# Forget attention with high and low parts on 128 rows, interleaved with its own projection

## The diff under test

- The projection order is now v, forget gate, u and vg, then q and k in pairs of units (two heads a pair).
- q, k, v and the probabilities are split into high and low parts. q's parts lie stacked on 128 rows (high on one half, low on the other) against k's high part on both halves, and a second matmul takes k's low part. v's parts lie side by side as 128 weight columns; P's parts are the moving side, and the result has channels on the partitions.
- The order of pieces is head by head. One quarter of a q or k unit (`ch_part`) stands between pieces of the heads before.
- GpSimd scales P by the reciprocal of its sum ahead of the transposes; ACT and DVE write its two parts.
- The attention half of `split("m2", ...)` is gone; `fa_split` makes its two parts without transposes. The output projection begins with the gating's channels.

The core of the diff:

```diff
+    def qk_units(j):
+        for what in range(2):
+            u = U_QK2 + 2 * j + what
+            w_ahead(u + 2)
+            G.take(("ch", u), (qk_lo, ("k" if what else "q", j)))
+            for part in range(4):
+                do("ch_part", u, "n1", part)
+                if part == 3:
+                    do("qk2", j, what)
                 yield
...
+    for _ in qk_units(0):
+        step(gg, 1)
...
+    for n in range(36):
+        if n % 8 == 0 and n < 32:
+            sides = qk_units(n // 8 + 1) if n < 24 else side_work()
...
+        if n < 32:
+            do("fa_s", n)
+            do("fa_scale", n)
+        if n > 5 and n % 4 == 2:
+            do("fa_o", n // 4 - 1)
+        if 2 <= n < 34:
+            do("fa_t", n - 2)
+        if n in (26, 27, 30, 35):
+            do("fa_split", (26, 27, 30, 35).index(n))
+        step(gg)
+        if n < 28 or n in (31, 33):
+            go = next(sides) or go
...
+        def qk2(j, what):                       # ScalarE
+            u = U_QK2 + 2 * j + what
+            b, _ = BANK[("ch", u)]
+            on.wait_ge(*dense.at((u, 0)))
...
+            X, name = ((QS, "q"), (KH2, "k"))[what]
+            act(X[j % 2][0:64, 0, :], psum[b][0:64, :], ACT.Copy, qk_hi.up((name, j, 0)))
+            act(X[j % 2][64:128, 1, :], psum[b][64:128, :], ACT.Copy, qk_hi.up((name, j, 1)))
+            if what:
+                act(X[j % 2][64:128, 0, :], psum[b][0:64, :], ACT.Copy, qk_hi.up((name, j, 2)))
+                act(X[j % 2][0:64, 1, :], psum[b][64:128, :], ACT.Copy, qk_hi.up((name, j, 3)))
...
+        def qk2(j, what):                       # VectorE
...
+                k, l = KH2[j % 2], KL2[j % 2]
+                on.wait_ge(*qk_hi.at(("k", j, 3)))
+                tt(l[0:64, 0, :], top, k[0:64, 0, :].bitcast(F32), ALU.subtract, qk_lo.up(("k", j, 0)))
+                tt(l[64:128, 0, :], top, k[0:64, 0, :].bitcast(F32), ALU.subtract, qk_lo.up(("k", j, 1)))
+                tt(l[0:64, 1, :], bot, k[64:128, 1, :].bitcast(F32), ALU.subtract, qk_lo.up(("k", j, 2)))
+                tt(l[64:128, 1, :], bot, k[64:128, 1, :].bitcast(F32), ALU.subtract, qk_lo.up(("k", j)))
...
         def fa_s(n):                            # TensorE
...
-            mm(p[:, 0:nk], QK2[psl, h // 2, qb * 128:(qb + 1) * 128], QK2[psl, 4 + h // 2, 0:nk], True, False)
+            on.wait_ge(*qk_lo.at(("q", h // 2)))
+            on.wait_ge(*qk_lo.at(("k", h // 2)))
+            q = QS[j][:, i, qb * 128:(qb + 1) * 128]
+            mm(p[:, 0:nk], q, KH2[j][:, i, 0:nk], True, False)
+            mm(p[:, 0:nk], q, KL2[j][:, i, 0:nk], False, False)
...
+        def fa_o_(h):                           # TensorE
...
+            on.wait_ge(*fa_v.at(("pt", 4 * h + 3)))
+            hi, lo = (t_[:].rearrange("p k n -> p (k n)") for t_ in (PTH, PTL))
+            for k in range(4):
+                c = slice(k * 512, k * 512 + (4 - k) * 128)
+                mm(p[:, k * 128:512], VV[:, k, h, :], hi[:, c], k == 0, False, k > 0)
+                t = mm(p[:, k * 128:512], VV[:, k, h, :], lo[:, c], False, True, k > 0)
```

More of the change, by code:

```diff
@@ L46, in unit_plan @@
     plan.append(("w_in_2", range(8), [(2560, 8)], 128))
-    for c in P2_CH:
-        plan.append(("w_in_2", range(8), [c], 128))
     plan += tok2[4:]
+    for j in range(4):
+        plan.append(("w_in_2", range(8), [P2_CH[j]], 128))
+        plan.append(("w_in_2", range(8), [P2_CH[4 + j]], 128))
     for n in range(2):
-        for k in range(0, 8, 2):
+        for k in MIX_K:
             plan.append(("w_out_2", range(k, k + 2), [(n * 512, 512)], 512))
@@ L309, in program @@
                  NW=zb("nw1", [128, 512], F32, 64), VN=zb("vn1", [128, 512], F32, 66), S=zb("s1", [128, 512], F32, 124))]
-    WS = zb("ws", [128, 8, 128], F32, 104)
-    TB = zb("tb", [128, 896], F32, 108)
-    SELF = zb("self", [96, 1024], F32, 112)
[L314 to L326, removed]
+    WS = sb("ws", [128, 8, 128], F32, C0 + 3)
+    TB = sb("tb", [128, 896], F32, C0 + 7)
+    SEL = sb("sel", [96, 8, 128], BF16, C0 + 7)
+    C3 = sb("c3", [96, 512], BF16, C0 + 10.5)
+    XS2 = zb("xs2", [128, 4, 1024], F32, 48)
+    QS = [zb(f"qs{i}", [128, 2, 512], F32R, 48 + 4 * i) for i in range(2)]
+    KH2 = [zb(f"kh{i}", [128, 2, 512], F32R, 56 + 4 * i) for i in range(2)]
+    KL2 = [zb(f"kl{i}", [128, 2, 512], F32R, 64 + 4 * i) for i in range(2)]
+    VV = zb("vv", [128, 4, 8, 128], F32R, 72)
+    U2 = zb("u2", [128, 4, 512], F32, 88)
+    VG = zb("vg", [128, 4, 512], F32, 96)
+    ATT = zb("att", [128, 4, 512], F32, 104)
+    SELF = zb("self", [96, 1024], F32, 112)
+    LF = zb("lf", [8, 512], F32, 116)
+    LG = zb("lg", [8, 512], F32, 118)
+    VSQ = [zb(f"vsq{i}", [128, 512], F32, 120 + 2 * i) for i in range(2)]
+    PTH = zb("pth", [128, 5, 384], F32R, 112)
+    PTL = zb("ptl", [128, 5, 384], F32R, 118.5)
+    P2 = [zb(f"p2{i}", [128, 512], F32, 125 + 2 * i) for i in range(3)]
     XS3 = zb("xs3", [128, 4, 1024], F32, 92)
@@ L366, in program @@
     fg_p, fg_a, fg_v = mark("fg_p"), mark("fg_a"), mark("fg_v")
-    fa_p, fa_a, fa_v, fa_o = mark("fa_p"), mark("fa_a"), mark("fa_v"), mark("fa_o")
+    fa_p, fa_a, fa_v, fa_g = mark("fa_p"), mark("fa_a"), mark("fa_v"), mark("fa_g")
+    qk_hi, qk_lo, v_lo = mark("qk_hi"), mark("qk_lo"), mark("v_lo")
     gm_p, gm_a, gm_v, gm_g = mark("gm_p"), mark("gm_a"), mark("gm_v"), mark("gm_g")
@@ L376, in program @@
     in_w = lambda u: (s_w[u % NS], 16 * (u // NS + 1))
-    U_Z, U_OUT, U_V2, U_F, U_QK2, U_U2, U_OUT2, U_UP, U_DOWN = 24, 28, 36, 40, 41, 49, 57, 65, 109
+    U_Z, U_OUT, U_V2, U_F, U_U2, U_QK2, U_OUT2, U_UP, U_DOWN = 24, 28, 36, 40, 41, 49, 57, 65, 109
     USED = {}
     for u in range(NU):
-        USED[u] = (u, 3) if 12 <= u < 40 or 49 <= u < 65 else (u, 0)
+        USED[u] = (u, 3) if 12 <= u < 40 or 41 <= u < 49 or 57 <= u < 65 else (u, 0)
     hs = lambda t_, h: t_[:, h * 128:(h + 1) * 128]
@@ L713, in program @@
     for tb in range(4):
-        G.take(("tok", U_V2, tb), (proj, ("v2", tb)), True)
+        G.take(("tok", U_V2, tb), (v_lo, (tb, 1)), True)
     for i in range(4):
@@ L730, in program @@
     do("forget")
[L731 to L741, removed]
+    for u0, name in ((U_U2, "u2"), (U_U2 + 4, "vg")):
+        for tb in range(4):
+            G.take(("tok", u0, tb), (proj, (name, tb)), True)
+        for i in range(4):
+            w_ahead(u0 + i + 2)
+            do("tok", u0, i, "n1", SLOT0, 512)
+            if u0 == U_U2 and i == 1:
+                G.take("cum_a", (fg_a, "lt"))
+                do("cum_a")
+            if u0 == U_U2 and i == 3:
+                G.take("cum_b", (fg_v, "c"))
+                do("cum_b")
+        for tb in range(4):
+            G.let_go(("tok", u0, tb))
     def gmlp():
@@ L763, in gmlp @@
             yield
[L765 to L769, removed]
-                yield
[L771 to L779, removed]
-        BANK[("fa", b)] = (b, emptied[b])
-    ga = forget_attention()
@@ L782, in program @@
[L782 to L803, removed]
+    FA_S, FA_T, FA_O = (4, 3), (5, 6), 7
+    gg = gmlp()
+    G.over((0, 1, 2))
+    ids, i = G.ids, G.i
+    def qk_units(j):
[7 more added lines that the diff above has]
+                    do("qk2", j, what)
+                yield
@@ new lines, in side_work @@
+    def side_work():
+        for tb in range(4):
+            split("m2", tb, 1)
+            yield
+        G.over((0, 1, 2, 3))
+        go = tok_out(U_OUT2, "m2", SLOTM, 512)
+        step(go)
+        yield
+        step(go)
+        yield go
+    for _ in qk_units(0):
+        step(gg, 1)
+    for b in FA_S + FA_T + (FA_O,):
+        BANK[("fa", b)] = (b, emptied[b])
+    go = None
+    for n in range(36):
+        if n % 8 == 0 and n < 32:
+            sides = qk_units(n // 8 + 1) if n < 24 else side_work()
+        if n == 31:
+            emptied[3], emptied[4] = (fa_a, ("p", 31)), (fa_a, ("p", 30))
+        if n < 32:
[10 more added lines that the diff above has]
+            go = next(sides) or go
@@ L804, in program @@
+    emptied[5], emptied[6], emptied[7] = (fa_v, ("pt", 30)), (fa_v, ("pt", 31)), (fa_v, ("o", 7))
     while step(go):
         pass
-    out_last(2, U_OUT2 + 4, "m2", "n2", SLOT0)
+    G.over(range(8))
+    out_last(2, U_OUT2 + 4, "m2", "n2", SLOTM)
     do("gain", 3)
@@ L856, in x_from, with pt_at, pt_from @@
         return psum[b][:, :].rearrange("p (k n) -> p k n", k=4)
+    def pt_at(tile, qb):
+        return tile[:, 0:qb + 1, qb * 128:(qb + 1) * 128] if qb < 3 else tile[:, 1:5, 0:128]
+    def pt_from(n):
+        qb = n % 4
+        return psum[FA_T[n % 2]][:, 0:(qb + 1) * 128].rearrange("p (k n) -> p k n", n=128)
     def swa_keys(qb):
@@ L904, in b2_load @@
             load_gain("norm_mix_g_2")
+            on.wait_ge(*rope_v.at(("qo", 3)))
             for cb in range(4):
@@ L1001, in scan_keys, with fa_scale @@
                 e.tensor_tensor(h3(W["KD"][:]), k3, b4r(EGL[:, d, cb, :]), ALU.mult).then_inc(scan_g.up(("kd", d, r)), 1)
```

(152 more changed lines are left out.)

24 lines of the change are left out of this document (11 added, 13 removed).

## What the kernel has to compute

```python
def second_block(x, ...):
    xn = rmsnorm(h, norm_mix_g[layer])
    proj = xn @ w_in[layer]
    q, k, v = ...                       # 8 heads of 64 each
    log_f = jax.nn.log_sigmoid(proj[..., G_END:] + b_forget[layer])
    att = forgetting_attention(q, k, v, log_f)
    uv = jax.nn.gelu(proj[..., V_END:G_END])
    u, vg = ...
    sg = chunked_spatial_gating(u, vg, gmlp_norm_g[layer], w_spatial[layer], b_spatial[layer])
    mix = jnp.concatenate([att, sg], axis=-1)
    h = h + mix @ w_out[layer]
    h = h + conv_ffn(rmsnorm(h, norm_ffn_g[layer]), ...)

def forgetting_attention(q, k, v, log_f):
    c = jnp.cumsum(log_f, axis=1)
    # for each block of 128 queries, all keys up to it:
    logits = jnp.einsum('bqhd,bkhd->bhqk', qi, k) * scale + ci[..., None] - c_k
    p = jax.nn.softmax(jnp.where(causal, logits, -jnp.inf), axis=-1)
    return jnp.einsum('bhqk,bkhd->bqhd', p, v)
```

## The kernel as it stood

| What | Value |
|---|---|
| median of 3 runs | 1098.58 us |
| the profiled execution's own time | 1095.82 us |
| its span | 1094.0 us |
| PE / DVE / ACT / POOL busy | 1023.9 / 462.6 / 436.5 / 402.2 us |
| granted TensorE clock, mean | 0.970 |
| PE's share of the chain that ended last | 79% |
| PE busy, 540 to 680 us (q and k ending, u, vg, attention, transposes) | 136.4 of 140 us |
| attention pieces run (first and last reduction start) | 558.7 to 657.7 us |
| two evictions of neighbouring q/k units start (dense, 24 matmuls a unit) | 535.28 and 540.72 us |
| ACT exponential of a piece, median, and its accumulator read | 0.528 and 0.193 us |
| DVE row maximum of a piece, median | 0.491 us |
| POOL `vg<-vg,rparams` in the gating, x4 | 1.27 us each |

### One profiled run, no edit

How to read it: one execution, slowest core, us unless ns; L and a number is a source line. 1 busy time by engine, 2 the same in 40 slices (tenths; PEclk the granted TensorE clock), 3 DMA queues, 4 the chain that set the end, 5 groups by cost and what they waited for, 6 DMA issues and landing times.

```text
span 1094.0 us, 13021 instructions
## 1 busy us (share of the span) xinstructions
PE 1023.9 (94%) x5382; PEld 850.4 (78%) x5382; DVE 462.6 (42%) x768; ACT 436.5 (40%) x778; POOL 402.2 (37%) x213
## 2 busy tenths in 40 slices
PE   4998997779999899979999999989999999999987
PEld 4886885658889888868777767878888888888876
DVE  5443244387666435240112263243333333474434
ACT  5443751524455126234234443353333333432223
POOL 2432581630002154343332323245353535354440
PEclk9998998869999899999999999999999999999998
DMA  7322221000000006232211201133322333233312
GB/s 272 113 61 77 96 82 54 1 1 1 1 2 1 1 1 225 76 116 77 87 68 58 59 1 58 58 104 107 99 97 96 96 96 97 96 97 97 98 36 77
DMA packets 22730, 80.41 MB, mean 73 GB/s; under 512 B 2480, under 2 KB 2736, under 8 KB 22544
## 3 DMA queue, kind: packets, MB, share of 16 engines
q1 hardware_dynamic: 21808, 77.95, 21.8%
q10 hardware_dynamic: 864, 1.64, 0.4%
HBM read 77.48 MB, written 2.10 MB: 73 GB/s over the span
## 4 chain that ended last, share of the span: by engine, by line
PE 79%; DVE 12%; ACT 5%; POOL 2%; issue 1%; DMA 1%; DVEq 0%; ACTq 0%; POOLq 0%
PE bank L1725 74%; PE bank L1733 4%; DVE qk L1320 2%; DVE xs L1320 1%; DVE vc L1320 1%; DVE r L1314 1%; DVE xl L1314 1%; DVE mp L1314 1%; ACT qk L1031 1%; DVE swr L1314 1%; ACT wh L1031 1%; ACT xs L1031 1%; DMA gain<-in_pr 0%; POOL kb L998 0%; ACT L1031 0%
## 5 line engine op out<-in xcount | busy, mean ns | idle before, releaser
L935 POOL TENSOR_TENSOR wl<-raw,wh 128x1024 fp32r<-128x1024 f32 (+1 forms) x131 | 315.0, 2410 | 476.8 <-ACT wh L1031 476.8
L1725 PE MATMUL bank<-xh,wh 128*128 128x512 f32 (+1 forms) x544 | 208.6, 383 | 4.8 <-DVE xl L1314 4.8
L1725 PE MATMUL bank<-xl,wh 128*128 128x512 f32 (+1 forms) x544 | 208.1, 383 | 0.0
L1725 PE MATMUL bank<-xh,wl 128*128 128x512 f32 (+1 forms) x544 | 208.1, 382 | 0.0
L1031 ACT ACTIVATE wh<-raw 128x1024 fp32r<-128x1024 f32 (+1 forms) x131 | 135.6, 1042 | 128.8 <-PE bank L1725 128.5
L1725 PE MATMUL bank<-wh,xh 128*128 128x512 f32 (+1 forms) x352 | 140.4, 399 | 10.8 <-DVE xl L1314 7.2
L1725 PE MATMUL bank<-wl,xh 128*128 128x512 f32 (+1 forms) x352 | 135.8, 386 | 0.0
L1725 PE MATMUL bank<-wh,xl 128*128 128x512 f32 (+1 forms) x352 | 135.8, 386 | 0.0
L1725 PEld LDWEIGHTS bank<-xh,wh 128*128 128x128 f32 x544 | 104.0, 191 | 24.6 <-issue 3.8
L1725 PEld LDWEIGHTS bank<-xh,wl 128*128 128x128 f32 x544 | 103.9, 191 | 19.5
L1725 PEld LDWEIGHTS bank<-xl,wh 128*128 128x128 f32 x544 | 103.8, 191 | 19.0
(11 more groups left out here) (227 smaller groups left out, 1505.7 us busy)
## 6 DMA issues: line engine op xcount, KB each, us to landing
raw<-in_wflat SPq DMA_DIRECT2D x127, 512.0 KB, 3.5
h<-in_x SPq DMA_DIRECT2D x4, 512.0 KB, 5.4
h<-in_x SPq DMA_DIRECT2D x1, 2048.0 KB, 9.5
gain<-in_pr SPq DMA_DIRECT2D x3, 512.0 KB, 3.5
consts<-in_cf SPq DMA_DIRECT2D x1, 1472.0 KB, 9.2
raw<-in_wflat SPq DMA_DIRECT2D x4, 272.0 KB, 2.7
out<-outt ACTq DMA_DIRECT2D x4, 256.0 KB, 2.1
out<-outt SPq DMA_DIRECT2D x4, 256.0 KB, 2.1
```

The lines of the kernel that those rows point to most:

```text
L935: e.tensor_tensor(WL[u % NS][:, 0:n], RAW[u % NS][:, 0:n], WH[u % NS][:, 0:n].bitcast(F32), ALU.subtract).then_inc(w_lo.up(u), 1)
L1725: return e.matmul(o, l, r_, start=start, stop=stop, skip_group_check=part)
```

## Expected

TensorE was taken to bound the stretch (busy 136.4 of 140 us from 540 to 680 us). 26 us saved against 35 us of added waits and clock gave 9 us slower; it named 1106 us, range 1093 to 1117 us.

## Measured

Change in run time: +2.1%.

The changed kernel takes 1121.37 us (median of 4, 1120.64 to 1124.69) against 1098.51 us: ratio 1.0212, 95% interval 1.0196 to 1.0228. It is 22.9 us slower; the forecast's sum gave 9 us slower, and its range ended at 1117 us. The profiled execution has a span of 1119.9 us, 25.9 us above that of before.

What follows compares the result with a forecast made beforehand.

Steps and rivals of the forecast that it cites:

- the work taken from TensorE: Attention over 8 heads: scores and P times V products take 12 and 9 us less, 16 dropped transposes 2 us.
- the four waits for the parts of k: First score of each pair of heads waits for four ScalarE copies, then four VectorE subtractions: 5.5 us, four times, 22 us.
- the pieces' own chain: Behind the last q and k unit: 1.1 us of TensorE work against over 3 us; last twelve pieces cost about 3 us.
- the gating: First gating matmul, a piece behind four GpSimd multiplications of 1.27 us that wait for P's first scaling: about 5 us more.
- the clock: TensorE's clock falls where it waits: five waits should cost about 1 us each, 5 us.
- 3 of idle: TensorE from 540 to 680 us: some 3 of the present 3.6 us of idle were counted as saved.

## Looking back

### Why the prediction had the direction right and the size wrong

**The main cause.** The change lets TensorE do attention with less work, but for that ScalarE and VectorE must split every unit of q and k into a high and a low part. Before, there was one copy of 0.6 us a unit, ahead of the attention. Now a k unit has four copies and then four subtractions, 5.3 us from first to last, and a q unit two and two, 2.6 us. All of it stands in the same fixed orders as the softmax steps of the pieces, and TensorE waits for these. With this splitting left out (one copy by each engine, the matmuls unchanged, part of the result lost) the kernel took 1097.0 us, ratio to the kernel before 0.9994 (0.9977 to 1.0011): the whole loss of 22.9 us was gone. TensorE then waited 18.2 us less (16.8 of them for k's parts) and was busy 5.3 us less with the same matmuls. With the same operations only overlapped by halves it took 1115.3 us.

**Right: the work taken from TensorE.** The forecast had 23 us less. From start to next start, the scores of 512 columns fell from 1.06 to 0.46 us, and a head's P times V products take 1.21 us where 2.3 were worked out for before. With the splitting left out TensorE's busy time was 18.9 us below that of the kernel before, at a slightly lower clock. The saving doesn't show in the time because it came back as waiting and as slower matmuls.

**Right in place and price, incomplete in its reason: the four waits for the parts of k.** They were put at 22 us and measured 23.3 us, each behind four copies and four subtractions. The prediction's reason was that nothing else stands in TensorE's order there. Putting other matmuls there doesn't win the time back. With the q and k units begun four quarters (5.4 us of matmuls) ahead the wait for k's parts fell to 4.7 us, and the time was still 1120.3 us. The row maximum of a piece whose scores were issued at 621.76 us then came at 627.56 us, right behind the last subtraction in VectorE's order. The Trainium skill, page "PSUM — Partial Sum Buffer", section "Engine vs sequencer instructions", says that the queues of ScalarE, VectorE and GpSimd are strict FIFO; the trace agrees, by that row.

**The step that failed: ScalarE and VectorE were taken to have room beside the pieces.** The prediction gave the pieces' own chain (maximum, exponential, scaling, parts of P) 3 us, and only in the last twelve pieces. Measured in the changed kernel were 12.5 us of waits for P, its parts and q's parts. About half, 6.3 us, stands behind the last k unit, from 676 us on. With the splitting left out these last pieces still had 7.5 us, so this half is the chain of the pieces itself, put at less than half of its size. The rest stands in the dense part, where nothing was forecast: 1.2 us for q's parts, and twice 2.4 us for P's low part, where the splitting of a q unit had come between two row maxima. With the splitting left out these three came to 2.0 us in sum. Nothing is overloaded: from 560 to 700 us VectorE is busy 75 and ScalarE 59 of 140 us. The order of their steps alone doesn't explain the time either: moving the reciprocal and P's low part one piece later in VectorE's order left it at 1121.1 us.

**Mis-sized: the gating.** Put at 5 us, it measured 7.6 us. Four multiplications of GpSimd were counted, but not the four normalisations of VectorE behind them. These took 7.7 us together (1.74 us at the median) beside GpSimd's work; in the kernel before they came later, alone, and took 0.68 us each. The wait could not be won back by itself. With the gating matmuls three pieces later the time was 1120.9 us: the wait for them was gone, and that for the exponential went from 2.5 to 7.8 us. With VectorE's reciprocal and P's low part one piece later the wait was 1.7 us, and the time 1121.1 us.

**Mis-sized in busy time: the clock.** It was put at 5 us for five waits. TensorE's busy time fell by 13.6 us and not by 23, so about 9 us went to slower matmuls, if the 23 are right. The 5.3 us of busy time that went with the splitting are the part of this that a run shows. Behind a wait of 5.7 us dense matmuls started 0.42 us apart, and one piece later 0.23; the granted clock was 0.83 from 560 to 700 us and 0.98 from 560 to 660 us before. But slower matmuls are not lost time in full. With matmuls whose results are unused put into three of the four waits for k's parts the clock was 0.91, and the kernel gained only 0.5 to 0.6 us behind each, by one trace of each kernel, while other waits grew. The price of the clock over the whole stretch stays open.

**The sum.** Forecast: 23 us of work and 3 of idle saved, 35 us of waits and clock against them, 9 us slower. (That is 1107.6 us; the time named, 1106 us, is 1.6 less than the sum.) Measured in the traces: 39.5 us more idle and 13.6 us less busy, 25.9 us of span. With the forecast's 5 us for the clock counted as busy time, 12.5 of the 16.9 us between them are idle time, most of it in the pieces' chain (12.5 us of waits in place of 3) and the gating (7.6 in place of 5), and 4.4 are busy time of TensorE.

**What stays open.** Whether the splitting could be spread thin enough, one copy and one subtraction to a piece, to lose nothing was not tried. Whether the block costs by its length or by the sum of its work is not settled: overlapped by halves, with the same work, the kernel's ratio was 1.0171 (1.0139 to 1.0203) against 1.0212 (1.0196 to 1.0228). Even with the splitting left out TensorE waits 26.1 us in this stretch, against 4.5 us before, which is about what it saved in work. So the change would need more than that to win.

### What to carry to other kernels

Before moving work from a full engine to helpers that look half idle, write down the helpers' lists in order, and count the longest block that comes between two steps the full engine waits for; the sum of their busy time said little here (75 and 59 of 140 us). When a wait is found, move the waiting work once: if the wait only changes its name and the time stays, look at the block behind it and not at the order around it. Price the slower matmuls behind a wait too, but not in full: here, holding the clock gave back 0.5 to 0.6 us a wait.

### What was not expected of the hardware

- VectorE's float32 multiplications of two SBUF tiles (128x512) slowed from 0.684 us to 1.744 us at the median, once 2.8 us, when GpSimd worked in SBUF at the same time. The Trainium skill, page "SBUF — State Buffer", section "Who interferes with whom", says that a VectorE instruction with two SBUF inputs contends with a GpSimd instruction that reads SBUF; the trace agrees:

```profile
L1055 POOL TENSOR_TENSOR vg<-vg,rparams x4: 1260/1487/1710, 569.8 to 573.9; 128x512 f32<-128x512 f32 x4
L1376 DVE TENSOR_TENSOR vg<-vg,vss x4: 1662/1744/2823, 571.1 to 576.1; 128x512 f32<-128x512 f32 x4
```

  These are lines of the view of the tile vg of the changed kernel (ns, min/median/max, first and last start). GpSimd's own multiplications went from 1.271 to 1.487 us at the median. With VectorE's reciprocal and P's low part one piece later GpSimd had finished them (563.7 to 568.7 us) before VectorE began at 569.4 us: then both had their old times, 1.266 and 0.688 us at the median, and only the normalisation that met GpSimd's subtraction of a weight's parts took 2.8 us.
- ScalarE's copies and VectorE's operations on two inputs take as long on 64 partitions as on 128: 0.59 and 0.69 us (64x512), against 0.598 and 0.691 us (128x512) in the kernel before. Laying parts out on halves of the rows so doubles the number of operations without making any of them shorter.
